# Two streams of delta-rule tiles eight loop positions apart, with the sample tile inside the loop

### Which function is being tuned?

```python
def wkv7_scan(r, decay, k, v, kk, a, S0):
    def step(S, inp):
        r_t, w_t, k_t, v_t, kk_t, a_t = inp
        sa = -jnp.einsum('bhvk,bhk->bhv', S, kk_t)
        S = (S * w_t[:, :, None, :] + sa[..., None] * (kk_t * a_t)[:, :, None, :]
             + v_t[..., None] * k_t[:, :, None, :])
        return S, jnp.einsum('bhvk,bhk->bhv', S, r_t)
...
    o_a = attn_fn(q, k, v, rel_bias).reshape(B, T, D_ATTN)
...
    o_b, wkv1 = rwkv7_time_mix(zx, wkv0, w0, w_decay_up, a0, w_iclr_up, w_rg_up, k_k, k_a, r_k, gn_g, gn_b)
    merged = gates[..., :D_MODEL] * (o_a @ w_out_attn) + gates[..., D_MODEL:] * (o_b @ w_out_rwkv)
```

### What does the change do?

A helper `streams(g)` says which tile stands at which of its 16 positions at loop position g. The even tile of a round keeps its positions and the odd tile runs eight positions behind. Where both have work at a position, levels (3 to 12) are called first. The loop grows from 128 to 136 positions, and tile 16, the sample tile, goes through its positions 0 to 7 at loop positions 128 to 135. Its last three level products and steps are called behind the loop, between state steps 1 to 3. The attention output tiles 0 to 3 are now called between state steps 2 and 8; behind step 8 no such tile stands until tile 4. The bonus products, `decays` and the first weight conversion of the output projection stand at other positions.

```diff
@@ -357,6 +357,13 @@
         def scored(t):
             return TILES[t][1], (t + 1) * P if t < TT else T + TS
+
+        LAST = 16 * NR_ + 8
+
+        def streams(g):
+
+            both = [(2 * ((g - 8 * q) // 16) + q, (g - 8 * q) % 16) for q in range(2) if g >= 8 * q]
+            return sorted([(n, p) for n, p in both if n <= NT], key=lambda x: not 3 <= x[1] < 13)
         def prelude(eng, link, hp, k):
@@ -908,37 +915,27 @@
                     act.wait_ge(o_ev, hp * KS + KS)
                     act.activation(oah[:, hp, :], oaT[:, hp, :], ACT.Copy).then_inc(oah_done, 1)
-            for g in range(16 * NR_):
-                rnd, p = divmod(g, 16)
-                a, b = 2 * rnd, 2 * rnd + 1
-                if p == 0:
-                    a_turned(a)
-                if p == 1:
-                    a_at(a)
-                    a_turned(b)
-                if p == 2:
-                    a_at(b)
-                    a_cv(a)
-                    a_cv(b)
-                if p == 2 and rnd % 2 == 0 and rnd < NR_ - 2:
-                    decays(rnd // 2 + 1)
-                if p == 13:
-                    a_wu(a)
-                    a_wu(b)
-                if p == 14:
-                    a_out(a)
-                if p == 15:
-                    a_out(b)
+            for g in range(LAST):
+                for n, p in streams(g):
+                    if p == 0:
+                        a_turned(n)
+                    if p == 1:
+                        a_at(n)
+                    if p == 2:
+                        a_cv(n)
+                    if p == 13:
+                        a_wu(n)
+                    if p == 14:
+                        a_out(n)
+                if g % 32 == 8 and g // 32 < HP - 1:
+                    decays(g // 32 + 1)
                 a_attn(g)
-                if g == 16 * NR_ - 12:
+                if g == LAST - 12:
                     act.wait_ge(sc_mm, NT - TT)
                     act.wait_ge(saved, HP - 1)
                     high(U_OA, U_OA % 2)
-            a_turned(NT)
-            a_at(NT)
-            a_cv(NT)
             a_wu(NT)
             act.wait_ge(gm_mm, NT + 1)
             act.wait_ge(gm_dve, NT + 1)
@@ -1266,25 +1263,23 @@
                 if p in A_PV[0:2]:
                     v_own(hp, A_PV.index(p))
-            for g in range(16 * NR_):
-                rnd, p = divmod(g, 16)
-                a, b = 2 * rnd, 2 * rnd + 1
-                if p < 2:
-                    v_masks(a + p)
-                if 3 <= p < 13:
-                    for n in (a, b):
-                        (v_level_p, v_level_x)[(p - 3) % 2](n, (p - 3) // 2)
+            for g in range(LAST):
+                if g % 32 == 28 and g // 32 < HP - 1:
+                    v_bonus(g // 32 + 1)
+                if g == 12:
+                    v_bonus(0)
                 if g == 14:
                     dve.wait_ge(g_out[0], 16 * NG + 16)
                     dve.wait_ge(g_out[1], 16 * NG + 16)
-                if p >= 14:
-                    v_out(a + p - 14)
-                if g == 9:
-                    v_bonus(0)
-                if p == 9 and rnd % 2 and rnd < NR_ - 1:
-                    v_bonus(rnd // 2 + 1)
-                v_attn(g)
-            v_attn(16 * NR_)
+                for n, p in streams(g):
+                    if p == 0:
+                        v_masks(n)
+                    if 3 <= p < 13:
+                        (v_level_p, v_level_x)[(p - 3) % 2](n, (p - 3) // 2)
+                    if p == 14:
+                        v_out(n)
+                if g <= 16 * NR_:
+                    v_attn(g)
             dve.wait_ge(gm_act, NT)
@@ -1309,15 +1304,18 @@
                 else:
                     tt(SS[:, 0, :, :], src, NN4[:, :, :], ALU.add).then_inc(chain_ev, 1)
             chain(1)
-            v_masks(NT)
+            v_level_x(NT, 2)
             chain(2)
-            for lev in range(4):
-                v_level_p(NT, lev)
-                chain(3 + lev)
-                v_level_x(NT, lev)
-                if lev == 3:
-                    attn_part(0)
+            v_level_p(NT, 3)
+            chain(3)
+            v_level_x(NT, 3)
+            attn_part(0)
+            chain(4)
+            chain(5)
+            attn_part(1)
+            chain(6)
             chain(7)
+            attn_part(2)
             dve.wait_ge(gm_mm, NT + 1)
             for c, b in enumerate((bank(0, 0), bank(0, 2))):
                 tt(zs[:, 2 * c:2 * c + 2, 1 + S0:1 + W], b[:, 0:L].rearrange("p (a c) -> p a c", a=2),
@@ -1328,15 +1326,13 @@
                 i = dve.tensor_copy(NN4[:, hp, :], on)
             i.then_inc(gm_dve, 1)
             dve.wait_ge(gm_dve, NT + 1)
-            attn_part(1)
             chain(8)
-            attn_part(2)
+            attn_part(3)
             for i in range(2):
                 dve.wait_ge(fin_mm, i + 1)
                 dve.tensor_copy(fin_sb[:, i, :, :], ps[:, 4 + i, 0:HP * DH].rearrange("p (a v) -> p a v", a=HP))\
                    .then_inc(fin_ev, 1)
-            attn_part(3)
             for m in range(HP):
                 y = zs[:, 2 * HP + m, :]
@@ -1836,26 +1832,22 @@
                 if p in A_S:
                     scores(hp, A_S.index(p))
-            for g in range(16 * NR_):
-                rnd, p = divmod(g, 16)
-                a, b = 2 * rnd, 2 * rnd + 1
-                if p < 2:
-                    p_scores(a + p)
-                if p == 2:
-                    p_cv(a)
-                    p_cv(b)
-                if 3 <= p < 13:
-                    for n in (a, b):
+            for g in range(LAST):
+                for n, p in streams(g):
+                    if p == 0:
+                        p_scores(n)
+                    if p == 2:
+                        p_cv(n)
+                    if 3 <= p < 13:
                         (p_level_p, p_level_x)[(p - 3) % 2](n, (p - 3) // 2)
-                if g == 7:
+                    if p == 13:
+                        p_wu(n)
+                    if p == 14:
+                        p_out(n)
+                if g == 11:
                     bonus(0)
-                if p == 7 and rnd % 2 and rnd < NR_ - 1:
-                    bonus(rnd // 2 + 1)
-                if p == 13:
-                    p_wu(a)
-                    p_wu(b)
-                if p >= 14:
-                    p_out(a + p - 14)
+                if g % 32 == 27 and g // 32 < HP - 1:
+                    bonus(g // 32 + 1)
                 p_attn(g)
@@ -1889,38 +1881,38 @@
                                  MT[part[e], a, c, :] if c < NCH else MT4[part[e], a, :],
                                  SS[part[e], c if c < NCH else NCH + 1, a, :])
                 ins.then_inc(chain_mm, 1)
-            p_scores(NT)
             pe.wait_ge(gm_dve, NT)
             pe.wait_ge(gm_act, NT)
             flip(5, stv, st_mm)
             chain(1)
-            p_cv(NT)
+            p_level_x(NT, 2)
             chain(2)
-            for lev in range(4):
-                p_level_p(NT, lev)
-                chain(3 + lev)
-                if lev == 3:
-                    attn_tile(0, 0, 2)
-                p_level_x(NT, lev)
-                if lev == 3:
-                    attn_tile(0, 2, 4)
-            chain(7)
+            p_level_p(NT, 3)
+            attn_tile(0, 0, 2)
+            chain(3)
+            p_level_x(NT, 3)
+            attn_tile(0, 2, 4)
+            chain(4)
             p_wu(NT)
             attn_tile(1, 0, 2)
+            chain(5)
             pe.wait_ge(wu_ev, NT + 1)
             p_whole(0)
+            attn_tile(1, 2, 4)
+            chain(6)
+            attn_tile(2, 0, 2)
+            chain(7)
+            attn_tile(2, 2, 4)
             pe.wait_ge(chain_ev, NCH)
             ins = p_chunks(0, [slice(32 * hp, 32 * hp + 32) for hp in range(HP)], *zip(*[sample_out(hp) for hp in range(HP)]))
             ins.then_inc(gm_mm, 1)
-            attn_tile(1, 2, 4)
+            attn_tile(3)
             pe.wait_ge(gm_dve, NT + 1)
             chain(8)
-            attn_tile(2)
             flip(4, SS[:, NCH, :, :], fin_mm)
             pe.wait_ge(chain_ev, NCH + 1)
             flip(5, SS[:, 0, :, :], fin_mm)
             pe.wait_ge(gm_act, NT + 1)
-            attn_tile(3)
             pe.wait_ge(fin_ev, 2)
             for m in range(HP):
                 q = 2 * (m % 3)
```

### What did one profiled run look like?

One profiled execution on the slowest core, in us unless ns is written; L12 is line 12 of the kernel. 1 busy time (PEld: TensorE's weight loads), 2 busy tenths in 40 slices (PEclk: granted clock), 3 DMA queues, 4 the chain that ended last, 5 costly groups with the idle time before them and its releaser, 6 DMA issues.

```text
span 1123.3 us, 25462 instructions
## 1 busy us (share of the span) xinstructions
PE 1061.5 (94%) x11068; PEld 979.2 (87%) x11068; DVE 397.8 (35%) x924; ACT 346.7 (31%) x613; POOL 363.4 (32%) x247
## 2 busy tenths in 40 slices
PE   6799999999998989899898899999999999999995
PEld 5699899999997767677696899999999999999995
DVE  2400100076035666666546766322222222100003
ACT  4521222243333444444232323322322232211112
POOL 0554433343323250500231242343343334333430
PEclk9899999999999999899998999999999999999998
DMA  9865546334311000022242432223322322223212
GB/s 369 303 219 209 188 160 225 106 117 136 136 41 45 12 13 14 10 67 105 77 136 71 126 94 76 76 75 97 89 75 79 108 75 63 78 87 93 77 51 80
DMA packets 117035, 119.57 MB, mean 106 GB/s; under 512 B 5412, under 2 KB 102864, under 8 KB 113624
## 3 DMA queue, kind: packets, MB, share of 16 engines
q1 hardware_dynamic: 111872, 111.86, 31.2%
q10 hardware_dynamic: 5080, 6.48, 1.8%
HBM read 105.71 MB, written 12.61 MB: 105 GB/s over the span
## 4 chain that ended last, share of the span: by engine, by line
PE 86%; DVE 7%; DMA 2%; issue 2%; ACT 2%; SPq 1%; POOL 1%; DVEq 0%; ACTq 0%
PE ps L1469 82%; DMA ada_w<-in_w_ada 2%; PE ps L1799 2%; SPq L433 1%; DVE s_sb L1219 1%; PE ps L1699 1%; DVE mt L1390 0%; DVE oal L1259 0%; DVE s_sb L1253 0%; POOL w_lo L573 0%; DVE gring L1388 0%; PE ps L2043 0%; DVE Pb L1190 0%; DVE y_sb L1462 0%; ACT mgh L971 0%
## 5 line engine op out<-in xcount | busy, mean ns | idle before, releaser
L573 POOL TENSOR_TENSOR w_lo<-w_raw,w_hi 128x2048 fp32r<-128x2048 f32 (+1 forms) x67 | 287.0, 4284 | 610.5 <-ACT w_hi L708 610.5
L1469 PE MATMUL ps<-hh,w_hi 128*128 128x274 f32 x1376 | 292.3, 294 | 4.6 <-DVE hl L1073 3.0
L1469 PE MATMUL ps<-hh,w_lo 128*128 128x274 f32 x1376 | 289.4, 291 | 0.0
L1469 PE MATMUL ps<-hl,w_hi 128*128 128x274 f32 x1376 | 287.9, 290 | 0.0
L1469 PEld LDWEIGHTS ps<-hh,w_hi 128*128 128x128 f32 x1376 | 219.7, 190 | 11.7 <-issue 9.1
L1469 PEld LDWEIGHTS ps<-hl,w_hi 128*128 128x128 f32 x1376 | 219.4, 190 | 0.0
L1469 PEld LDWEIGHTS ps<-hh,w_lo 128*128 128x128 f32 x1376 | 219.0, 190 | 0.0
L708 ACT ACTIVATE w_hi<-w_raw 128x2048 fp32r<-128x2048 f32 (+1 forms) x67 | 119.2, 1780 | 105.2 <-PE ps L1469 100.2
L1469 PE MATMUL ps<-ah,w_lo 128*128 128x274 f32 x352 | 73.7, 291 | 0.0
L1469 PE MATMUL ps<-al,w_hi 128*128 128x274 f32 x352 | 73.5, 290 | 0.0
L1469 PE MATMUL ps<-ah,w_hi 128*128 128x274 f32 x352 | 73.3, 290 | 0.0
(11 more groups left out here) (355 smaller groups left out, 1487.3 us busy)
## 6 DMA issues: line engine op xcount, KB each, us to landing
w_raw<-in_w_ffn_in SPq DMA_DIRECT2D x44, 512.0 KB, 5.0
w_raw<-in_w_in SPq DMA_DIRECT2D x42, 512.0 KB, 4.9
ada_l<-in_w_ada SPq DMA_DIRECT2D x16, 1024.0 KB, 5.9
ada_w<-in_w_ada SPq DMA_DIRECT2D x8, 1024.0 KB, 14.0
w_raw<-in_w_ffn_out SPq DMA_DIRECT2D x16, 384.0 KB, 4.0
gring<-g_d SPq DMA_DIRECT2D x20, 274.0 KB, 2.8
w_raw<-in_w_ffn_out SPq DMA_DIRECT2D x16, 320.0 KB, 3.3
g_d<-gst SPq DMA_DIRECT2D x16, 274.0 KB, 3.1
```

The costliest lines, as they stand in the source:

```text
L573: pool.tensor_tensor(w_lo[:, s, 0:cols], w_raw[:, s, 0:cols], w_hi[:, s, 0:cols].bitcast(F32), ALU.subtract).then_inc(lo_done, 1)
L1469: return pe.matmul(out, lhsT, rhs, start=start, stop=stop)
```

### How fast was the old version?

| what | value |
|---|---|
| median of three executions | 1128.43 us (1126.93 to 1130.94) |
| the profiled execution, its own time | 1125.07 us |
| span of the profile | 1123.3 us |
| TensorE (PE) busy | 1061.5 us, 94% |
| VectorE (DVE) busy | 397.8 us, 35% |
| ScalarE (ACT) busy | 346.7 us, 31% |
| GpSimd (POOL) busy | 363.4 us, 32% |
| chain that ended last, by engine | PE 86%, DVE 7% |
| granted TensorE clock over the span | 0.979 |

### What was expected?

The prediction took TensorE to bound the loop, busy 179.1 of 200 us. Interruptions cost 16 us, less 5 us of old waits and 2.8 us behind the loop: about 8 us slower, 1136 us, range 1117 to 1150.

### Faster or slower?

Run time went up by 2.2%.

The changed kernel takes 1153.66 us (median of 4 executions, 1152.01 to 1155.47) against 1128.39 us before (1126.93 to 1130.94): 25.3 us slower, ratio 1.0222 with a 95% interval of 1.0198 to 1.0246. The profiled execution took 1153.89 us, its span is 1152.2 us.

The account below looks back on a forecast made before the run.

Parts of the forecast that it names:

- +16 us for masks and outputs: In the loop, masks and outputs interrupt the other tile's levels 32 times; half cost about 1.0 us each, 16 us.
- -5 us of the waits of before: In the loop, an estimated 5 us of the 13.2 us of named TensorE waits come back.
- -2.8 us behind the loop: In the 20 us behind the loop, the 2.8 us more that a better order can win come back.
- The bound: In the loop, TensorE bounds at 179.1 of 200 us, VectorE 126.2 us; a better order can win at most 20.9 us.
- the 1.0 us: Cost per poorly filled interruption in the loop: masks' 1.42 us on VectorE less TensorE's 0.45 us level product.
- The wait that was to stay: At each head pair's start the wait stays, as the attention output's copy still precedes the levels; no size given.
- the rival: In the loop, attention items fill the interruptions, half of 20.9 us idle goes, about 1118 us; chance of faster 0.31.

### Why was the prediction right in its direction and wrong in its size?

The forecast was 1136 us, 8 us slower, as a sum of +16 us for masks and outputs that interrupt the other tile's levels, -5 us of the waits of before that would come back, and -2.8 us behind the loop. The kernel took 1153.66 us against 1128.39 us, 25.3 us slower. The direction and part of the mechanism were right, the size was not.

**The bound.** That TensorE bounds the loop, with little idle time to win, held: it was busy 179.1 of 200 us before. With the change the loop's idle time rose from 20.9 to 40.1 us and its granted clock fell from 0.96 to 0.92.

**The main cause, and the term that was too small.** The forecast saw that VectorE works in order and that one tile's masks would hold up the other tile's next masked copy. It missed who else stands behind them: the scaling of the attention rows. TensorE's transposes wait for it, and they stand ahead of the next level product in TensorE's list. With the change the transposes waited 16.9 us in the loop, before it 3.3 us. With VectorE's attention step called ahead of the masks and outputs, and nothing else altered, the changed kernel took 1141.2 us, 12.4 us less, and that wait fell to 1.4 us. The same reordering in the kernel before changed nothing (ratio 1.0013, interval 0.9989 to 1.0036). So, by the medians, 12.4 of the 25.3 us are VectorE's masks and outputs in front of its attention steps, a collision that the distance of eight positions creates. (One of the four executions with the new order took 1153.1 us, the others 1140.0 to 1142.1 us, so this size is less sure than the fall of the wait.) An interruption cost more than the 1.0 us that the forecast took from the length of a mask less one product: where nothing else disturbed it the wait was 1.59 us, and 2.7 us with GpSimd at work. Nor is the length of the masks the main thing: with three of the four mask operations left out (0.43 us in place of 1.42 us) the change still cost 22.0 us (1142.2 against 1120.1), so it explains 3 to 4 us, hardly more than the noise.

**The steps that failed.** The forecast's sum is one of idle time alone: +16 us of interruptions, -5 us of old waits, -2.8 us behind the loop, net +8. Measured between the same marks in the two traces, TensorE's idle time rose by 17.8 us. In the first seven of the eight rounds it rose by 15.0 us, where the forecast had 16 - 5 = 11: the 5 us did not come back. At the end of the loop it rose by 4.3 us, for which the sum had no term. Behind the loop it fell by 1.5 us, not 2.8. And a term is missing altogether: the same products kept TensorE busy 8.4 us longer (202.8 to 211.2 us), as the granted clock fell (0.95 to 0.91 in the seven rounds). The sum took busy time as fixed. A large piece of this stands near the loop's start, which begins with the even tile alone: there the clock was 0.63 for 20 us, where the kernel before had 1.00. I estimate it at about 7 us (20 x 0.37). No run held the clock fixed, so how much of the 8.4 us the idle time brings about stays open.

**The wait that was to stay.** The forecast said that the wait at each head pair's start stays, since the copy of the attention output stands in front of the levels. In substance it did, under another name: in the loop the wait for the masks fell from 7.1 to 0.7 us, and the wait for the levels' masked copies rose from 4.6 to 12.6 us. At the starts of the second to fourth head pair TensorE waited 2.33, 3.04 and 1.09 us for masks before the change, and 1.76 us each for a masked copy after it. Where the last operation on those outputs stands (572.90 to 573.62 us, between the masks and a masked copy), TensorE waits 1.97 us for the masked copy. The 5 us that were to come back did not.

**The end of the loop, which the sum did not have.** The loop has eight more positions. The forecast priced none of them; it only counted idle time behind the loop. From tile 14's masks to the first state product the kernel before takes 25.4 us and the changed one 36.6 us. Of these 11.2 us, 4.3 us are added idle time on TensorE; the rest is mostly work that moved into this stretch (697 matmul records, not 537). Behind it the kernel is 4.1 us shorter, again mostly because products moved (375 records, not 432). With the distance of eight but the sample tile behind the loop as before, the kernel took 1156.9 us, so the sample tile's move itself wins about 3 us and the shift carries the loss.

**What the order of VectorE's list does not remove.** With the attention step first, the kernel took 1129.8 us without a shift, 1138.7 us with a distance of four (sample tile behind the loop) and 1141.2 us with a distance of eight (sample tile inside). So a price of the distance remains, and it is not in proportion to the distance. At distance eight TensorE's idle time is still 8.0 us above that of the unshifted kernel, 6.3 us of it in the seven rounds, where most positions hold one tile's level, and 3.0 us at the end, with 1.4 us less behind the loop; its busy time is 5.0 us higher. At distance four the idle time is 9.3 us higher, 2.09 us of which is one wait behind a scaling that took 2.71 us beside GpSimd's weight conversion and 0.49 us without it. That single levels without a partner cost the rest is argued from the order of the calls and not shown by a run of its own.

**The GpSimd part** was seen in neither the sum nor the rival. The scaling of 128x256 rows took 1,034 ns on average with the change and 478 ns before. In the timeline it runs from 425.93 to 427.17 us beside GpSimd's product from 425.62 to 427.02 us. The Trainium skill, "SBUF — State Buffer", section "Who interferes with whom", says that VectorE in a two-port mode, which a tensor-with-scalar operation can enter, and GpSimd take one port pair in turn, and the second one blocks until the first is through. The trace agrees: the scaling ends 0.15 us after GpSimd's product, and in the last head pair, where GpSimd does nothing, it takes 0.35 us. TensorE's wait at that place is then 1.59 us, where it is 2.70 and 2.73 us in the two head pairs before. So GpSimd adds about 1.1 us to such a wait, an estimated 3 us in three head pairs; no run took GpSimd's work away.

**The rival** named for the other side, attention items that fill the interruptions (1118 us), did not occur: the attention items were themselves what waited.

### What carries over to other kernels?

When two streams are shifted against each other, list for every position what each in-order engine has to do, and look for a short operation that a third chain waits for behind a long one of another stream; calling the awaited one first was worth 12.4 us here, and made no measurable difference where the streams were not shifted. Price a distance by its ends as well, where a stream runs without its partner, and by what the thinner work does to TensorE's clock: here the same products kept it busy 8.4 us longer. A mask or an evacuation is not priced by its length alone, but by what stands behind it in the list: cut to a third of their length, the masks gave back 3 to 4 us of the loss, and moved behind the attention step, with the outputs, 12.4 us. When marks in two traces are compared, count the products between them first: of the 11.2 us by which the end of this loop grew, 4.3 us were idle time. And look at what GpSimd runs beside VectorE when calls move: one moved conversion stretched a scaling from 0.49 to 2.71 us.

### What did the runs show of the hardware that was not expected?

The changed loop begins with the even tile alone (the odd tile's first mask operation starts at 367.03 us), and the granted clock stood well below 1 for long there; windows of the profile after:

```profile
355.00:360.00 5.00, 3.18 (x38) 2.35 (x38) 1.87 (x9) 2.48 (x8) 0.98 (x1) 0.76 0.13 40
360.00:380.00 20.00, 16.84 (x206) 11.96 (x202) 9.24 (x32) 4.67 (x15) 8.50 (x8) 0.63 0.01 2
380.00:390.00 10.00, 8.34 (x204) 6.50 (x206) 5.23 (x20) 5.11 (x17) 4.12 (x13) 1.00 0.09 27
```

TensorE was 64% busy from 355 to 360 us, and in the next 20 us the clock averaged 0.63, between its levels of 1.2 and 2.4 GHz. It then came back while the engine was 83% busy with gaps. The 20 us at the low clock hold 206 matmul records, as many as the next 10 us (204), and still read as 84% busy (16.84 of 20.00). So in such a stretch the busy share hides that the engine gets little done. Leaving out 14 us of mask work on VectorE, which is busy 63% of the loop (126 of 200 us), made even the kernel before 7.6 us faster, more than half of what was left out.
